# The attention mixers of a four-layer decoder trunk: compressed branch inside the task loop, sums in PSUM, four-tile key pieces and fused mixing

**Profile.** How to read it: one execution, slowest core, us unless ns; L and a number is a source line. 1 busy time by engine, 2 the same in 40 slices (tenths; PEclk the granted TensorE clock), 3 DMA queues, 4 the chain that set the end, 5 groups by cost and what they waited for, 6 DMA issues and landing times.

```text
span 2279.8 us, 42005 instructions
## 1 busy us (share of the span) xinstructions
PE 2171.8 (95%) x17523; PEld 2074.8 (91%) x17523; DVE 1453.1 (64%) x1703; ACT 941.3 (41%) x1111; POOL 149.7 (7%) x166
## 2 busy tenths in 40 slices
PE   7999999999999979899999999769999999999997
PEld 6999999999999945699999999459999999999997
DVE  5764977646665558476557646656765765677663
ACT  3443354434444325344344444324444444434432
POOL 3000110001001000010010001001001000101000
PEclk9999999999999979899999999989999999999999
DMA  6555446554553533345546554423564555454550
GB/s 212 184 180 172 148 153 192 178 200 147 185 194 122 174 130 111 139 155 179 202 140 192 176 194 155 142 73 114 186 206 143 185 181 182 136 186 148 184 194 29
DMA packets 286122, 370.78 MB, mean 163 GB/s; under 512 B 12247, under 2 KB 212360, under 8 KB 285924
## 3 DMA queue, kind: packets, MB, share of 16 engines
q1 hardware_dynamic: 282378, 364.57, 48.5%
q10 hardware_dynamic: 3610, 4.28, 0.5%
HBM read 364.87 MB, written 8.11 MB: 164 GB/s over the span
## 4 chain that ended last, share of the span: by engine, by line
PE 46%; issue 9%; DVE 7%; ACT 1%; POOL 1%; POOLq 0%; DVEq 0%; ACTq 0%
PE ps L1368 13%; PE ps L1370 13%; PE ps L1369 13%; PE ps L1590 1%; DVE probs L1117 1%; DVE kt_dec L1170 1%; PE ps L1423 1%; PE ps L1427 1%; PE ps L1424 1%; DVE y L1342 1%; PE ps L1580 1%; DVE x L1348 1%; PE ps L1547 1%; PE ps L1376 1%; DVE small L1103 0%
## 5 line engine op out<-in xcount | busy, mean ns | idle before, releaser
L855 DVE TENSOR_TENSOR w_low_ring<-wstage,w_high_ring 128x2048 fp32r<-128x2048 f32 x332 | 728.6, 2229 | 263.5 <-ACT w_high_ring L625 184.3
L1368 PE MATMUL ps<-x_hi,w_high_ring 128*128 128x264 f32 x3112 | 889.4, 286 | 5.2 <-DVE w_low_ring L855 5.0
L1370 PE MATMUL ps<-x_hi,w_low_ring 128*128 128x264 f32 x3112 | 885.4, 285 | 0.0
L1369 PE MATMUL ps<-x_lo,w_high_ring 128*128 128x264 f32 x3112 | 884.3, 284 | 0.0
L1368 PEld LDWEIGHTS ps<-x_hi,w_high_ring 128*128 128x128 f32 x3112 | 587.1, 189 | 7.0 <-issue 6.2
L1369 PEld LDWEIGHTS ps<-x_lo,w_high_ring 128*128 128x128 f32 x3112 | 588.6, 189 | 0.0
L1370 PEld LDWEIGHTS ps<-x_hi,w_low_ring 128*128 128x128 f32 x3112 | 587.5, 189 | 0.0
L1368 PE MATMUL ps<-h_hi,w_high_ring 128*128 128x264 f32 x1664 | 475.3, 286 | 4.1 <-issue 4.1
L1370 PE MATMUL ps<-h_hi,w_low_ring 128*128 128x264 f32 x1664 | 475.4, 286 | 0.0
L1369 PE MATMUL ps<-h_lo,w_high_ring 128*128 128x264 f32 x1664 | 474.3, 285 | 0.0
L625 ACT ACTIVATE w_high_ring<-wstage 128x2048 fp32r<-128x2048 f32 (+2 forms) x172 | 306.9, 1816 | 300.0 <-PE ps L1370 288.2
(11 more groups left out here) (284 smaller groups left out, 1800.5 us busy)
## 6 DMA issues: line engine op xcount, KB each, us to landing
wstage<-in_ffn_w_in_dram SPq DMA_DIRECT2D x352, 512.0 KB, 5.1
wstage<-in_ffn_w_out_dram SPq DMA_DIRECT2D x160, 512.0 KB, 4.8
wstage<-in_conv_w_in_dram SPq DMA_DIRECT2D x48, 512.0 KB, 4.7
wstage<-in_nsa_w_in_dram SPq DMA_DIRECT2D x20, 512.0 KB, 4.9
wstage<-in_ffn_w_out_dram SPq DMA_DIRECT2D x32, 256.0 KB, 3.4
wstage<-in_conv_w_out_dram SPq DMA_DIRECT2D x16, 512.0 KB, 4.5
wstage<-in_cache_nsa_dram SPq DMA_DIRECT2D x16, 512.0 KB, 4.5
wstage<-in_diff_w_in_dram SPq DMA_DIRECT2D x16, 512.0 KB, 5.3
```

What stands on the lines that cost most here:

```text
L855: V.tensor_tensor(w_low_ring[:, u % RING, 0:n, 0:cols], wstage[:, stage_of["w", u] % RING, 0:n, 0:cols], w_high_ring[:, u % RING, 0:n, 0:c ...
L1368: MM(out, wh, hi, start=first, stop=False)
L1369: MM(out, wh, lo, start=False, stop=False)
L1370: return MM(out, wl, hi, start=False, stop=last)
```

**Starting point.**

| | before |
|---|---|
| time, median of 3 runs | 2280.57 us |
| profiled execution: own time, span | 2281.48 us, 2279.8 us |
| TensorE matmul busy | 2171.8 us (95%) |
| VectorE busy | 1453.1 us (64%) |
| ScalarE busy | 941.3 us (41%) |
| nsa `attend`, from the last gate drain to the last low part of z | 789.8 to 947.9 us |
| diff `attend`, from the last kv drain to the last low part of z | 1426.2 to 1527.7 us |
| mean granted TensorE clock | 0.981 |

**Computes.**

```python
# layer 1, nsa: three branches, gated. kc, vc = weighted sums of 32-row blocks; 16 heads, 4 groups, head dim 64
p_c = masked_softmax(q @ kc.T * scale, mask_c);  o_c = p_c @ vc          # compressed: 8 blocks
p_s = masked_softmax(q @ ks.T * scale, mask_s);  o_s = p_s @ vs          # selected (all blocks fit here)
p_w = masked_softmax(q @ kw.T * scale, mask_w);  o_w = p_w @ vw          # window
return gates[..., 0:1] * o_c + gates[..., 1:2] * o_s + gates[..., 2:3] * o_w
# layer 2, diff: 8 heads, 4 key/value heads, two maps each
p = masked_softmax(q @ k.T * HEAD_DIM ** -0.5, k_pos <= q_pos)
a = p[:, :, :, 0] - lam * p[:, :, :, 1]
o = a @ v;  return (rms_norm(o, subln_g) * (1.0 - lam_init)) @ w_out
```

**Modification.**

- The compressed branch of the prompt no longer ends before the loop. Its exponentials and weights (`cmp_weights`) are computed during task 1, its transposes go with the key piece of task 3, and its values are two matmuls in each task of branch 1, accumulated in the same PSUM bank as the task's own values. The eight large matmuls into banks 0 to 3 and the copy into `z_prompt` are gone; in branch 0, `task_add` copies instead of adding.
- Block sums of the cached rows accumulate in PSUM over the eight units and are copied once; so are the sampled scores of the selected branch, and those of diff.
- A key piece of diff has four tiles in place of two, in a bank of its own; two pieces per task in place of four.
- Mixing in diff: the two normalised maps are no longer scaled and then added by two passes; one fused instruction per map pair does `map0 - c * map1`, and the normaliser is applied when `o_tok` is written.
- Two weight splits of nsa move from before `attend` into its loop (n = 0 and 2); decode queries are formed between the block keys and the copies to `k_odd`; lambda is formed after the loop.
- The stores of tokens move from ScalarE's queue to SyncE's, after the loads of the first two cache units.

```diff
-        PIECES = {"nsa": 2, "diff": 4}
-        PLACES = {"nsa": (1, 3), "diff": (0, 1, 2, 3)}
+        PIECES = {"nsa": 2, "diff": 2}
+        PLACES = {"nsa": (1, 3), "diff": (1, 3)}
+        KEY_BANK = {"nsa": 7, "diff": 5}
+        SUMS = {"nsa": 5, "diff": 7}
+        PT_BANK = {"nsa": 7, "diff": 6}
+        CMP_AT = (3, 1)
...
# ScalarE, attend: removed before the task loop (the stores and the gate load go to store_tokens on SyncE)
-                    act.wait_ge(cmp_pt_done, 1)
-                    nc.scalar.activation(cmp_pt[:, :, :].rearrange("p a b -> p (a b)"), ps[:, 7, 0:2 * P],
-                                         ACT.Copy).then_inc(cmp_pt_copied, 1)
-                    act.wait_ge(cmp_out, 1)
-                    nc.scalar.activation(z_prompt[:, :, :].rearrange("p a b -> p (a b)"),
-                                         ps[:, 0:4, :].rearrange("p a b -> p (a b)"), ACT.Copy).then_inc(cmp_added, 1)
...
# VectorE
-                    V.tensor_copy(k_odd[64:128, :, 0, :], groups_t[0:64, :, 1, 0:SEQ]).then_inc(keys_odd, 1)
-                    V.tensor_copy(k_odd[64:128, :, 1, :], groups_t[0:64, :, 2, 0:SEQ]).then_inc(keys_odd, 1)
+                    decode_queries()
+                    for br in range(2):
+                        V.tensor_copy(k_odd[64:128, :, br, :], groups_t[0:64, :, 1 + br, 0:SEQ]).then_inc(keys_odd, 1)
...
-                        step(V.tensor_scalar(cf[:, 2:4], cf[:, 2:4], lam, -1.0, ALU.mult, ALU.mult))
-                        step(mix())
-                        V.tensor_tensor(maps[:, 0:2, :], maps[:, 0:2, :], maps[:, 2:4, :], ALU.add).then_inc(at_mixed, 1)
+                        step(V.tensor_scalar(cf[:, 2:4], cf[:, 2:4], lam, -1.0, ALU.mult, ALU.mult))
+                        step(V.tensor_tensor(cf[:, 2:4], cf[:, 2:4], esum[:, m % 4, 0:2], ALU.mult))
+                        for a in range(2):
+                            V.scalar_tensor_tensor(out=maps[:, a, :], in0=maps[:, 2 + a, :], scalar=cf[:, 2 + a:3 + a],
+                                                   in1=maps[:, a, :], op0=ALU.mult, op1=ALU.add).then_inc(at_mixed, 1)
...
-                        V.tensor_copy(o_tok[:, qt, 256 * g:256 * g + 256], ps[:, 6, 0:256]).then_inc(at_scaled, 1)
+                        V.tensor_tensor(o_tok[:, qt, 256 * g:256 * g + 256].rearrange("p (a d) -> p a d", a=2),
+                                        ps[:, 6, 0:256].rearrange("p (a d) -> p a d", a=2),
+                                        coef[:, m % 4, 0:2].unsqueeze(2).broadcast_to([P, 2, P]), ALU.mult)\
+                            .then_inc(at_scaled, 1)
...
-                    if piece:
+                    if kind == "nsa" and piece > 2 * DEC:
                         add_scores(piece - 1)
-                    V.tensor_copy(kt_dec[:, m % 2, :, :].rearrange("p a k -> p (a k)"), ps[:, 7, 0:2 * P])\
-                        .then_inc(cache_keys, 1)
+                    if kind == "nsa" and (n, where) == CMP_AT:
+                        V.tensor_copy(cmp_pt[:, :, :].rearrange("p t q -> p (t q)"), ps[:, 7, 256:512])\
+                            .then_inc(cmp_pt_copied, 1)
+                    keys = kt_dec[kind][:, m % 2, :, :].rearrange("p a k -> p (a k)")
+                    V.tensor_copy(keys, ps[:, KEY_BANK[kind], 0:keys.shape[1]]).then_inc(cache_keys, 1)
...
                     copy_piece(n, 1)
-                    if kind == "nsa" and 1 <= n <= DEC:
-
-                        dve.wait_ge(cache_summed, n)
-                        if n > 1:
-                            dve.wait_ge(blocks_added, n - 1)
-                        flat = kc_rows[:, :, :].rearrange("p g c -> p (g c)")
-                        (V.tensor_copy(flat, ps[:, 6, 256:512]) if n == 1 else
-                         V.tensor_tensor(flat, ps[:, 6, 256:512], flat, ALU.add)).then_inc(blocks_added, 1)
-                    copy_piece(n, 2)
+                    if kind == "nsa" and n == 1:
+                        cmp_weights()
+                    if kind == "nsa" and n in (0, 2):
+                        split_to(s.outs[0].unit0 + 1 + n // 2)
+                    if kind == "nsa" and n == DEC:
+
+                        dve.wait_ge(cache_summed, DEC)
+                        dve.wait_ge(cache_scored, 2 * DEC)
+                        V.tensor_copy(kc_rows[:, :, :].rearrange("p g c -> p (g c)"), ps[:, SUMS[kind], 0:256])\
+                            .then_inc(sums_kept, 1)
+                        V.tensor_copy(s_rows[:, 0, :], ps[:, SUMS[kind], 256:512]).then_inc(sums_kept, 1)
...
# TensorE, attend: removed before the task loop
-                    pe.wait_ge(cmp_probs, 1)
-                    pe.wait_ge(gates_tanh, 2)
-                    for qt in range(2):
-                        mm = TR(ps[:, 7, P * qt:P * qt + P], cmp_e[:, qt, :, :].rearrange("p h n -> p (h n)"), ident[:, :])
-                    mm.then_inc(cmp_pt_done, 1)
-                    pe.wait_ge(cmp_pt_copied, 1)
-                    pe.wait_ge(cmp_vals, 1)
-                    for c in range(NC):
-                        mm = MM(ps[:, c // 2, 256 * (c % 2):256 * (c % 2) + 256],
-                                vc_diag[:, 2 * c:2 * c + 2, :].rearrange("p h d -> p (h d)"),
-                                cmp_pt[:, :, :].rearrange("p t q -> p (t q)"), start=True, stop=True,
-                                skip_group_check=True)
-                    mm.then_inc(cmp_out, 1)
-                    pe.wait_ge(cmp_added, 1)
...
# TensorE, task_values
+                    if kind == "nsa" and br == 1:
+
+                        pe.wait_ge(cmp_pt_copied, 1)
+                        for a in range(2):
+                            c = 2 * g + a
+                            MM(ps[:, 6, P * a:P * a + P], vc_diag[:, 2 * c:2 * c + 2, :].rearrange("p h d -> p (h d)"),
+                               cmp_pt[:, qt, :], start=(a == 0), stop=False, skip_group_check=True)
...
# TensorE, sum_blocks and the loop
-                        mm = MM(ps[32 * i:32 * i + 32, 6, 256:512], block_strip[:, 28 - 4 * b:60 - 4 * b],
+                        mm = MM(ps[32 * i:32 * i + 32, SUMS[kind], 0:256], block_strip[:, 28 - 4 * b:60 - 4 * b],
                                 prod_dec[:, kt, 2 * pair:2 * pair + 2, :].rearrange("p g c -> p (g c)"),
-                                start=True, stop=True, skip_group_check=True)
+                                start=False, stop=(b == DEC - 1), skip_group_check=True)
...
-                    piece_step(n, 2)
-                    if kind == "nsa" and 1 <= n <= DEC:
-                        pe.wait_ge(blocks_added, n)
                     if n >= 2:
                         task_values(n - 2)
                     piece_step(n, 3)
...
# SyncE
+            def store_tokens(s):
+
+                kind = s.kind
+                sp.wait_ge(tok_copied, batch0[kind] + len(BATCHES[kind]))
+                if kind == "nsa":
+                    sp.wait_ge(gates_ready, 2)
+                    store(sp.dma_start(gate_scratch, gates[0:DEC, 2, :]), gates_out, "gates_out")
...
+                if kind == "nsa":
+                    store(sp.dma_start(new_nsa_win_sample[0, :, SEQ - 1], kv[:, :, 256:384]), tok_stored, "tok_stored")
+                    sp.wait_ge(gates_out, 16)
+                    sp.dma_start(gate_rows, gate_scratch.rearrange("b (r k) -> (b r) k", k=3))\
+                        .then_inc(gate_rows_loaded, 16)
+                assert stores["tok_stored"] == tok_stores[kind]
...
                     for b in range(DEC):
                         t = stage_of["c", s.cache0 + b]
+                        if b == 2:
+                            store_tokens(s)
                         slot_free(t)
```

More of the change, by code:

```diff
@@ L247, in trunk_kernel @@
         cmp_prod = place("cmp_prod", [P, GROUPS, N_CMP, CMP_BLOCK], at=arena + 24960)
[L248 to L251, removed]
+        cmp_s = place("cmp_s", [P, 2, 16, N_CMP], at=x_hi_at + 8704)
+        cmp_e = cmp_s
+        cmp_m = place("cmp_m", [P, 2, 16], at=x_hi_at + 9728)
+        cmp_pt = place("cmp_pt", [P, 2, P], at=arena + 45440)
         o_square = place("o_square", [P, 2, D_MODEL], at=tmp_at)
         even_tmp = place("even_tmp", [P, 64], at=arena + 19968)
-        kt_dec = place("kt_dec", [P, 2, 2, P], at=x_hi_at)
+        kt_dec = {"nsa": place("kt_pair", [P, 2, 2, P], at=x_hi_at), "diff": place("kt_dec", [P, 2, 4, P], at=x_hi_at)}
         prod_dec = place("prod_dec", [P, 2, GROUPS, P], at=x_hi_at + 2048)
@@ L340, in trunk_kernel @@
         cmp_probs = sem("cmp_probs")
-        cmp_pt_done = sem("cmp_pt_done")
         cmp_pt_copied = sem("cmp_pt_copied")
-        cmp_out = sem("cmp_out")
-        cmp_added = sem("cmp_added")
+        sums_kept = sem("sums_kept")
         keys_odd = sem("keys_odd")
@@ L473, in round_bank @@
         def round_bank(name):
-            return {"cmp": 4, "sel": 5, "win": 6, "diff": 5}[name]
+            return {"cmp": 4, "sel": 5, "win": 6, "diff": 7}[name]
         def round_cols(name):
```

(129 more changed lines are left out.)

8 lines of the change are left out of this document (3 added, 5 removed).

**Predicted.** TensorE was taken to set the end nearly everywhere, but to wait in turn with VectorE and ScalarE in the two attention stretches. 2280.6 - 15 (nsa) - 17 (diff) = about 2248 us, between 2232 and 2266 us.

**After the run.** The edit saved 1.6% of the run time.

The changed kernel takes 2242.47 us (median of four runs, 2237.83 to 2246.27) against 2279.14 us for the kernel before on the same chips: a ratio of 0.9838, 95% interval 0.9820 to 0.9856. The profiled spans are 2279.8 us before and 2241.7 us after, 38.1 us less.

What follows compares the result with a forecast made beforehand.

Steps and rivals of the forecast that it cites:

- The compressed branch leaves the path to the first task: -16 us.: Start of nsa: task scores directly follow compressed scores, 13.2 us go; with 3 us for moved weight splits, stretch -16 us.
- the 3 us forecast for them: Start of nsa: two weight splits, 4.5 us together, move behind the first scores; token copies still hold TensorE, 3 us counted.
- The loop nets to +1 us: Nsa's loop: block-sum waits of 2.3 + 6.2 us go; splits 4.5, weights 2.5, small matmuls about 3 us return.
- The strongest danger: stores on the queue ahead of the cache loads.: Both loops: SyncE's token stores delay cache loads from the third unit, gains lost, about 2290 us; slower given 0.04.
- Diff: -17 us, nearly all of the 17.1 and 3.3 us that TensorE waits.: Diff: waits for key copies (17.1 us) and first mix (3.3 us) nearly vanish, less wider copies and later loads: -17 us.
- Nsa's term of -15 us: Nsa as a whole: the shorter start, -16 us, and the loop, about +1 us, together give -15 us.

**Why the forecast held, and where two of its terms missed.**

**Main cause.** The 38 us are two removals on TensorE's path, 14.9 us in nsa and 22.3 us in diff. In nsa the first task no longer waits for the compressed branch: with that branch alone put back before the loop, the first task started 14.9 us later, the loop was 5.0 us shorter, and the kernel took 2254.2 us in place of 2242.5. With 3.0 us less behind the loop that is 6.8 us of nsa's 14.9 in the trace. The other 8.1 us came with the moved weight splits and the block sums kept in PSUM (8.5 us of TensorE's waits for them are gone); no run took these two apart. In diff's loop (70.2 to 48.9 us) TensorE and VectorE hand over less often, and each handover has less in front of it. Undone one upon the other, four-tile pieces are worth 10.7 us of the loop and the sampled scores summed in PSUM 7.0 us; the 3.6 us that are left are put down to the fused mixing. With the first undone the kernel took 2249.4 us, with both 2261.3 us. The order matters: the old mixing put back alone, with four-tile pieces kept, made the loop 6.3 us longer and the kernel 2247.3 us.

**"The compressed branch leaves the path to the first task: -16 us."** The mechanism is right: 13.2 us between the compressed scores and the first task's scores became 0.25 us. The way from the gate drain to the first task shrank by 19.6 us, not 16. The moved splits gave 3.4 us, near the 3 us forecast for them: before, TensorE waited 4.4 us for the block keys, and now 1.1 us for the last token copy. The surplus is the clock. Before, the 32 matmuls of the compressed scores took 7.0 us at a granted clock of 0.50:

```profile
799.15 0.27 PE L1480 MATMUL ps<-ident,vc_rep 64*128 64x64 f32 x1 [4.42 <-DVE vc_rep L1065]
799.36 7.01 PE L1485 MATMUL ps<-kc_diag,q_t 128*128 128x16 f32 x32
```

In the changed kernel they took 3.75 us at 1.00. That is luck and no property of the change: with two-tile pieces in diff, which touches nothing in nsa, the same matmuls took 6.3 us and the first task came 2.6 us later than in the changed kernel.

**"The loop nets to +1 us": 8.5 us of waits gone, 10 us of moved work back.** It measured +1.8 us, but by terms that cancel. The 8.5 us of waits for block sums went, as forecast, and the moved branch came back at its price (the loop was 5.0 us shorter without the compressed branch in it). What the forecast did not have was a wait of 5.5 us for cached keys in task 3. The ring has four slots; the fourth cache unit needs the slot of the second output weights, and that is free only when VectorE has split them, now in task 2. The load was issued at 817.1 us, 0.7 us after the split ended, and TensorE got the keys at 823.6 us. With both splits done in task 0 the wait was gone and the loop took 99.7 us in place of 105.4. The splits had been priced at the 4.5 us of VectorE that they take, and not at what the staging slot behind them holds up. Their own 4.5 us hardly came: with both in task 0 the loop was 3.9 us shorter than before the change, and the waits gone (8.5 us) less the moved branch (5.0 us) already make 3.5 us. That is an estimate by subtraction; no run left the splits out of the loop.

**"The strongest danger: stores on the queue ahead of the cache loads."** A load was late, but not by the stores: with the stores moved behind five cache units the fourth load left at the same time, the keys came 0.4 us sooner, and the stretch from the gate drain to diff's last kv drain was the same to 0.01 us, in one execution. Diff's loop took 48.9 us in both. The right effect had been put down to the wrong wait.

**"Diff: -17 us, nearly all of the 17.1 and 3.3 us that TensorE waits."** This is the term that was mis-sized: it measured -22.3 us, of which the loop -21.3 us. The waits fell from 20.4 to 4.8 us, which is the 15.6 us by which TensorE's idle time fell. The other 5.6 us is matmul busy time, 49.6 to 44.0 us for the same 332 to 334 matmuls. A chain of eight score matmuls takes 1.06 us and two chains of four 0.62 us each; four transposes take 0.66 us and two pairs 0.44 us each. So each chain has an end of about 0.2 us that no further matmul covers. The change saves 16 chains of each kind, about 6.4 us by these rows (an estimate); by line, the key scores fell from 20.4 to 17.8 us and the key transposes from 13.6 to 10.4 us. A list of waits holds only the idle part of a handover. The Trainium skill bears on both halves of this: "TensorE: Matmul & The Clock Gate", section "Part 2: What happens when you issue a matmul", has the drain of one matmul overlap the fill of the next, which an isolated one cannot have; "Trainium Kernel Development and Optimization", section "Performance Expectations", calls matmul busy time a bad metric for how close a kernel is to roofline, because matmuls are pipelined. The traces here agree: 5.6 us of busy time went with no work taken out.

**What nobody forecast.** From the last add into z to diff's projection the changed kernel is 2.9 us longer, though the code there is nearly the same. The first 29.1 us of it (24.5 before) ran at a granted clock of 0.59 against 0.72; the values of the sampled tokens in it took 3.6 + 3.6 us in place of 3.2 + 2.0 us. Behind them 1.6 us came back, as the next 28 us ran at 1.00 against 0.94. With both splits in task 0, or with the compressed branch back before the loop, the same stretch took 502.9 us, as before the change. What decides where the clock comes back was not tried.

So the forecast of 2248 us (its terms give 2248.6) came 5.5 us too high, nearly all of it by diff's term. Nsa's term of -15 us measured -14.9 us by luck, because 3.6 us more at its start were taken back by 0.8 us in the loop and 2.9 us behind it.

**What to carry to other kernels.**

When two engines take turns, price a handover by more than the listed wait: the chain's uncovered end counts too, so fewer and longer chains gained about a third more than the waits alone. Before moving a step of work in a ring of buffers, ask which slot it frees and which load waits for that slot; here its own duration hardly showed. Idle time of the faster engine is slack only if it lies outside the circle of waits: here VectorE idled 1.4 us in each task, and 0.9 us of added mixing still lengthened the task by 0.9 us. A part of 6 us can show in a stretch of one trace and not in the times, whose intervals here are 4 us either way.

**What the runs showed of the hardware.**

The clock of TensorE moved single stretches by 2 to 5 us between kernels whose code there is the same. The compressed scores took 3.75 us (changed kernel), 6.26 us (two-tile pieces in diff) and, with both splits in task 0,

```profile
796.82 6.23 PE L1481 MATMUL ps<-kc_diag,q_t 128*128 128x16 f32 x32
```

after the same wait of 1.1 us. In the changed kernel the six microseconds behind the wait for cached keys ran at half clock (1.2 GHz):

```profile
823.60:829.60 6.00, 6.00 (x30) 2.98 (x32) 1.75 (x5) 1.11 (x2) 1.08 (x2) 0.50 0.94 378
```

With the wait taken away the loop was 5.7 us shorter; what the half clock alone cost there was not separated from the wait.

Differences of this size between two such kernels should be read stretch by stretch, with the granted clock beside them.
